# A width-31 depthwise convolution on TensorE: four shifts of 32 channels before, eight shifts of 16 channels and two VectorE block transposes after

### What is the reference?

```python
def _causal_dwconv(buf, v, w):        # buf: 30 previous rows, v: (B, T, C), w: (31, C)
    ext = jnp.concatenate([buf, v], axis=1)
    out = lax.conv_general_dilated(ext, w[:, None, :], window_strides=(1,), padding='VALID',
        dimension_numbers=('NWC', 'WIO', 'NWC'), feature_group_count=v.shape[-1])
    return out, ext[:, ext.shape[1] - (k - 1):]
...
glu = b_val * jax.nn.sigmoid(b_gate)                      # 512 channels
conv_b, nb_b = _causal_dwconv(buf_b[j], glu, conv_b_w[j])
conv_b = conv_b + conv_b_bias[j]
y_b = jax.nn.silu(_layernorm(conv_b, ln_b_gamma[j], ln_b_beta[j])) * jax.nn.silu(b_z)
out = jnp.einsum('bte,ed->btd', jnp.concatenate([y_a, y_b], axis=-1), w_out_even[j])
```

### What does the change do?

The Z buffer holds 16 channels at eight shifts, the even and the odd tokens of a row are kept apart, and each matmul contracts eight shifts into 32 outputs: 16 channels for even and 16 for odd tokens. A block still has 32 matmuls, now of 256 columns (64 for the sample tile): two sides, four steps m, four groups g. Their result lies in the bank with even and odd tokens on different partitions. Two VectorE transposes of 32 x 32 blocks (`lift` from PSUM, `settle` from SBUF to `xb`) put rows and tokens back; ScalarE's `xb_` is gone, `sqb` reads `xb`, and the bias is added in `xbb`, `sqb` and `xc`. `glu` writes even and odd tokens apart, a shift is eight transfers instead of four, the step list has the convolutions and `lnsum` later, and a bank is released by `lift`.

```diff
-SLOTS = {"sum": 1, "gate": 10, "map": 4}
+SLOTS = {"sum": 1, "gate": 10, "map": 4, "conv": 4.5}
...
     elif name == "conv":
-        p.put("ACT", e, "xb", t, *rest)
-        p.put("ACT", e + 3 * f, "sqb", t, *rest)
+        p.put("DVE", e, "lift", t, *rest)
+        p.put("DVE", e + 3.5 * f, "settle", t, *rest)
+        p.put("ACT", e + 8 * f, "sqb", t, *rest)
         if rest[0] % 2:
-            p.put("DVE", e + 4 * f, "xbb", t, *rest)
-            p.put("DVE", e + 7 * f, "sqp", t, *rest)
+            p.put("DVE", e + 7 * f, "xbb", t, *rest)
+            p.put("DVE", e + 12 * f, "sqp", t, *rest)
...
-    c = [("v", t, 0), ("g", t, 0), ("v", t, 1), ("g", t, 1), ("z", t, 0), ("z", t, 1), ("cg", t, 0), ("ax", t, 0), ("conv", t, 0),
-         ("v", t, 2), ("g", t, 2), ("z", t, 2), ("bg", t, 0), ("conv", t, 1), ("az", t, 0), ("v", t, 3), ("g", t, 3), ("z", t, 3),
-         ("cg", t, 1), ("conv", t, 2), ("ax", t, 1), ("bg", t, 1), ("az", t, 1), ("conv", t, 3), ("cg", t, 2), ("ax", t, 2), ("lnsum", t),
-         ("bg", t, 2), ("az", t, 2), ("cg", t, 3), ("ax", t, 3), ("bg", t, 3), ("az", t, 3)]
+    c = [("v", t, 0), ("g", t, 0), ("v", t, 1), ("g", t, 1), ("z", t, 0), ("z", t, 1), ("cg", t, 0), ("ax", t, 0), ("v", t, 2),
+         ("g", t, 2), ("conv", t, 0), ("z", t, 2), ("bg", t, 0), ("az", t, 0), ("conv", t, 1), ("v", t, 3), ("g", t, 3), ("z", t, 3),
+         ("cg", t, 1), ("ax", t, 1), ("conv", t, 2), ("bg", t, 1), ("az", t, 1), ("cg", t, 2), ("ax", t, 2), ("conv", t, 3), ("bg", t, 2),
+         ("az", t, 2), ("cg", t, 3), ("lnsum", t), ("ax", t, 3), ("bg", t, 3), ("az", t, 3)]
...
-    Z = [sb(f"Z{i}", [128, 4, 608], BF16) for i in range(3)]
+    Z = [sb(f"Z{i}", [128, 8, 304], BF16) for i in range(3)]
...
         def conv(t, j):
             zt = Z[c.where("Z", (t, j))]
-            b = take(("conv", t, j), ("sqb", (t, j)))
+            b = take(("conv", t, j), ("lift", (t, j)))
...
-            for m in range(8):
-                for q in range(4):
-                    mm = pe.matmul(flat(t, b[32 * q:32 * q + 32, 0:T(t)]), lhsT=wconv[:, j, m, q, :], rhs=tap(t, zt[:, q, :], 0, 4 * m, 38),
-                                   start=(m == 0), stop=(m == 7), tile_position=(0, 32 * q))
+            half = T(t) // 2
+            for side in range(2):
+                for m in range(4):
+                    for g in range(4):
+                        row = zt[:, 4 * side + g, :]
+                        if t < S:
+                            src, dst = row[:, 4 * m:4 * m + 256], b[32 * g:32 * g + 32, side * 256:side * 256 + 256]
+                        else:
+                            src = row.rearrange("p (s l) -> p s l", l=19)[:, :, 4 * m:4 * m + 4]
+                            dst = b[32 * g:32 * g + 32, side * half:(side + 1) * half].rearrange("p (s l) -> p s l", l=4)
+                        mm = pe.matmul(dst, lhsT=wconv[:, j, m, 4 * side + g, :], rhs=src, start=(m == 0), stop=(m == 3), tile_position=(0, 32 * g))
...
-        def xb_(t, j):
...
         def sqb(t, j):
-            act.wait_ge(*past("pconv", (t, j)))
-            if j > 1:
-                act.wait_ge(*past("sqp", (t, 1)))
-            act.activation(out=wholeb(t, j), in_=bank(("conv", t, j))[:, 0:T(t)], func=AF.Square, bias=pa[:, j, 3:4]).then_inc(*up("sqb", (t, j)))
+            act.wait_ge(*past("settle", (t, j)))
+            act.activation(out=wholeb(t, j), in_=xb(t, j), func=AF.Square, bias=pa[:, j, 3:4]).then_inc(*up("sqb", (t, j)))
...
-            dve.scalar_tensor_tensor(out=tap(t, row, 30, 30, 38), in0=flat(t, x[:, 0:T(t)]), scalar=1.0, in1=flat(t, b[:, 0:T(t)]),
-                                     op0=ALU.add, op1=ALU.mult).then_inc(*up("glu", (t, j)))
+            if t < S:
+                dve.scalar_tensor_tensor(out=row[:, :, 15:271].rearrange("p r n -> p n r"), in0=x.rearrange("p (n r) -> p n r", r=2), scalar=1.0,
+                                         in1=b.rearrange("p (n r) -> p n r", r=2), op0=ALU.add, op1=ALU.mult).then_inc(*up("glu", (t, j)))
...
+        def lift(t, j):
+            dve.wait_ge(*past("pconv", (t, j)))
+            dve.wait_ge(*past("psum", {2: (3, 0, 7), 3: (1, 2, 7)}.get(t, (t, 0, 7))))
+            if j > 1:
+                dve.wait_ge(*past("sqp", (t, 1)))
+            dve.transpose(out=wholeb(t, j).rearrange("p (b h c) -> p h b c", h=2, c=32),
+                          in_=bank(("conv", t, j))[:, 0:T(t)].rearrange("p (h b c) -> p h b c", h=2, c=32)).then_inc(*up("lift", (t, j)))
+
+        def settle(t, j):
+            dve.wait_ge(*past("lift", (t, j)))
+            if t in (2, 3):
+                dve.wait_ge(*past("hn", (3, 0, 7)))
+                dve.wait_ge(*past("sq", (3, 0, 7)))
+            dve.transpose(out=xb(t, j).rearrange("p (b c r) -> p r b c", c=32, r=2),
+                          in_=wholeb(t, j).rearrange("p (b r i) -> p r b i", r=2, i=16)).then_inc(*up("settle", (t, j)))
...
-            n = 540 if t < S else 606
+            n = 268 if t < S else 301
             row = glu_row(t, j)
-            for s in range(4):
-                sp.dma_start(out=Z[i][32 * s:32 * s + 32, :, 0:n], in_=row[:, s:s + n]).then_inc(*up(f"shift{i}", (t, j), 16))
+            for s in range(8):
+                sp.dma_start(out=Z[i][16 * s:16 * s + 16, :, 0:n], in_=row[:, s % 2, s // 2:s // 2 + n]).then_inc(*up(f"shift{i}", (t, j), 16))
```

More of the change, by code:

```diff
@@ L363, in emit @@
     par = din("par", [128, 4 * 6 + 8 * 4])
-    wcv = din("wcv", [128, 128]); cst = din("cst", [128, 32 + 64])
-    sta = din("sta", [128, 4 * 160]); stb = din("stb", [128, 4 * 612]); stp = din("stp", [8, 128, 368])
+    wcv = din("wcv", [128, 256]); cst = din("cst", [128, 32 + 64])
+    sta = din("sta", [128, 4 * 160]); stb = din("stb", [128, 4 * 608]); stp = din("stp", [8, 128, 368])
     stbn = din("stbn", [16, 30, 512])
@@ L385, in emit @@
     stat = [sb("stat0", [128, 8, 512], BF16), sb("stat1", [128, 8, 512], BF16), sb("stat2", [128, 8, 128], BF16)]
-    glu = [sb("glu0", [128, 4, 544], BF16), sb("glu1", [128, 4, 544], BF16)]; glu_s = sb("glu_s", [128, 4, 612], BF16)
-    Z = [sb(f"Z{i}", [128, 4, 608], BF16) for i in range(3)]
+    glu = [sb("glu0", [128, 4, 2, 272], BF16), sb("glu1", [128, 4, 2, 272], BF16)]; glu_s = sb("glu_s", [128, 4, 2, 304], BF16)
+    Z = [sb(f"Z{i}", [128, 8, 304], BF16) for i in range(3)]
     cx = sb("cx", [128, 4, 514]); cx_s = sb("cx_s", [128, 4, 160])
-    wconv = sb("wconv", [128, 4, 8, 4, 32], BF16)
-    wcvs = sb("wcvs", [128, 128])
+    wconv = sb("wconv", [128, 4, 4, 8, 32], BF16)
+    wcvs = sb("wcvs", [128, 256])
     at = [sb(f"at{i}", [128, 512]) for i in range(NAT)]
@@ L397, in emit @@
     onesb = sb("onesb", [128, 128], BF16); c512 = sb("c512", [128, 128], BF16)
-    first16 = sb("first16", [128, 16]); start = sb("start", [128, 2])
+    first16 = sb("first16", [128, 16]); start = sb("start", [128, 2]); bsum = sb("bsum", [128, 2])
     pa = pars[:, 0:24].rearrange("p (j r) -> p j r", r=6)
@@ L450, in glu_row @@
     def glu_row(t, j):
-        return glu[t % 2][:, j, :] if t < S else glu_s[:, j, :]
+        return glu[t % 2][:, j] if t < S else glu_s[:, j]
     def cx_row(t, j):
@@ L851, in twice @@
             act.activation(out=glu_s[:, j, :], in_=glu_s[:, j, :], func=AF.Copy, scale=2.0).then_inc(*up("twice", j))
-        stages = {"square": square, "logexp": logexp, "early": early, "store": store, "twice": twice, "root": root, "th": th, "szb": szb, "xb": xb_, "sqb": sqb, "cgs": cgs, "a0": a0, "sza": sza, "m2": m2,
+        stages = {"square": square, "logexp": logexp, "early": early, "store": store, "twice": twice, "root": root, "th": th, "szb": szb, "sqb": sqb, "cgs": cgs, "a0": a0, "sza": sza, "m2": m2,
                   "lnroot": lnroot, "sln": sln, "hb": hb_, "tg": tg, "ue": ue, "szc": szc}
@@ L903, in wc @@
             dve.wait_ge(*past("half", 0))
-            dve.tensor_tensor(out=wconv[:, j].rearrange("p m q c -> p (m q) c"), in0=csts[:, 0:32].unsqueeze(1).broadcast_to([128, 32, 32]),
-                              in1=wcvs[:, 32 * j:32 * j + 32].unsqueeze(2).broadcast_to([128, 32, 32]), op=ALU.mult).then_inc(*up("wconv", j))
+            dve.tensor_tensor(out=wconv[:, j].rearrange("p m q (r c) -> p (m q r) c", r=2), in0=csts[:, 0:16].unsqueeze(1).broadcast_to([128, 64, 16]),
+                              in1=wcvs[:, 64 * j:64 * j + 64].unsqueeze(2).broadcast_to([128, 64, 16]), op=ALU.mult).then_inc(*up("wconv", j))
         def add(t, n, i):
@@ L922, in glu_ @@
                     dve.wait_ge(*past("gluh", (t - 1, j)))
-                dve.tensor_copy(out=row[:, 0:30], in_=glu_row(t - 1, j)[:, 512:542]).then_inc(*up("gluh", (t, j)))
+                dve.tensor_copy(out=row[:, :, 0:15], in_=glu_row(t - 1, j)[:, :, 256:271]).then_inc(*up("gluh", (t, j)))
                 dve.wait_ge(*past("gluh", (t, j)))
@@ L933, in glu_ @@
                 dve.tensor_scalar(out=gl32s[:, j, :], in0=gl32s[:, j, :], scalar1=0.5, scalar2=None, op0=ALU.mult).then_inc(*up("nbs", j))
```

(41 more changed lines are left out.)

### Where does the old version spend its time?

How to read it: one execution, slowest core, us unless ns; L and a number is a source line. 1 busy time by engine, 2 the same in 40 slices (tenths; PEclk the granted TensorE clock), 3 DMA queues, 4 the chain that set the end, 5 groups by cost and what they waited for, 6 DMA issues and landing times.

```text
span 703.3 us, 14362 instructions; the slowest of 8 cores (699.6 to 703.3 us)
## 1 busy us (share of the span) xinstructions
PE 666.8 (95%) x4060; PEld 320.0 (46%) x4060; DVE 439.8 (63%) x821; ACT 344.8 (49%) x606; POOL 50.1 (7%) x97
## 2 busy tenths in 40 slices
PE   1899999999999999999999999999999999999992
PEld 0334444444444444444445444545544455455440
DVE  3872238864578675477653346894577758855676
ACT  2633337654653423758623335654566533235673
POOL 0110001100010101101000001000001001010000
PEclk9999999999999999999999999999999999999997
DMA  8898689527162357955977999963605455471005
GB/s 193 177 215 179 108 152 171 86 37 121 31 107 45 61 91 175 155 150 90 238 133 189 162 232 156 192 82 69 120 2 91 93 115 105 85 121 33 1 32 243
DMA packets 32699, 85.06 MB, mean 121 GB/s; under 512 B 4832, under 2 KB 17632, under 8 KB 31200
## 3 DMA queue, kind: packets, MB, share of 16 engines
q0 software_dynamic: 13392, 45.85, 40.9%
q1 hardware_dynamic: 17792, 29.23, 16.4%
q10 hardware_dynamic: 1440, 9.06, 3.6%
HBM read 107.50 MB, written 11.86 MB: 170 GB/s over the span
## 4 chain that ended last, share of the span: by engine, by line
PE 82%; DMA 8%; DVE 3%; issue 3%; SPq 2%; ACT 1%; DVEq 1%; ACTq 0%
PE bank L541 26%; PE bank L637 17%; PE bank L646 16%; PE bank L662 7%; PE bank L591 4%; PE bank L652 4%; DMA Z<-glu 3%; DMA h<-xp 3%; PE bank L625 2%; PE bank L551 2%; PE bank L685 2%; DMA Z<-glu_s 1%; SPq L1160 1%; PE bank L672 1%; SPq L520 1%
## 5 line engine op out<-in xcount | busy, mean ns | idle before, releaser
L541 PE MATMUL bank<-rows,wring 128*128 128x512 bf16 (+1 forms) x1248 | 238.7, 346 | 3.0 <-DVE glu L934 1.6
L541 PEld LDWEIGHTS bank<-rows,wring 128*128 128x128 bf16 x1248 | 110.7, 98 | 122.9 <-issue 8.6
L646 PE MATMUL bank<-rows,wring 128*128 128x512 bf16 (+1 forms) x640 | 130.5, 347 | 0.0
L637 PE MATMUL bank<-rows,wring 128*128 128x512 bf16 (+1 forms) x640 | 120.7, 347 | 0.0
L646 PEld LDWEIGHTS bank<-rows,wring 128*128 128x128 bf16 x640 | 58.4, 98 | 62.7
L1124 POOL DMA_DIRECT2D wring<-wts x82 | 44.1, 540 | 586.6 <-PE bank L541 242.7
L1015 DVE TENSOR_TENSOR h<-bank,h 128x512 f32<-128x512 f32 (+1 forms) x80 | 47.6, 609 | 56.4 <-PE bank L637 55.6
L637 PEld LDWEIGHTS bank<-rows,wring 128*128 128x128 bf16 x640 | 56.5, 98 | 57.3 <-issue 1.0
L716 ACT ACTIVATE stat<-h 128x512 bf16<-128x512 f32 (+1 forms) x104 | 56.0, 552 | 48.2 <-DVE h L1027 34.7
L809 ACT ACTIVATE rows<-h 128x512 bf16<-128x512 f32 (+1 forms) x80 | 43.4, 562 | 57.3 <-DVE h L1015 56.3
L1021 DVE SCALAR_TENSOR_TENSOR at<-at,bank 128x512 f32<-128x512 f32 (+1 forms) x80 | 48.3, 604 | 28.4 <-ACT at L814 28.4
(11 more groups left out here) (99 smaller groups left out, 585.4 us busy)
## 6 DMA issues: line engine op xcount, KB each, us to landing
wring<-wts POOLq DMA_DIRECT2D x82, 512.0 KB, 7.6
Z<-glu SPq DMA_DIRECT2D x64, 135.0 KB, 7.2
h<-xp SPq DMA_DIRECT2D x8, 512.0 KB, 18.9
wide<-xp ACTq DMA_DIRECT2D x2, 2048.0 KB, 10.5
y_p<-h ACTq DMA_DIRECT2D x4, 1024.0 KB, 11.4
h<-xp SPq DMA_DIRECT2D x2, 2048.0 KB, 15.2
y_p<-h SPq DMA_DIRECT2D x3, 1024.0 KB, 4.1
Z<-glu_s SPq DMA_DIRECT2D x16, 151.5 KB, 5.5
```

Source lines behind the costliest of these rows:

```text
L541: mm = pe.matmul(b[:, 0:T(t)], lhsT=wt(t, chunk, k), rhs=src[:, k, 0:T(t)], start=(k == 0), stop=(k == 7))
L637: mm = pe.matmul(b[:, 0:T(t)], lhsT=wt(t, chunk, k), rhs=yc(t)[:, k, 0:T(t)], start=(k == 0), stop=(k == 7))
L646: mm = pe.matmul(b[:, 0:T(t)], lhsT=wt(t, (f"gate{l}", oc), k), rhs=hb(t)[:, k, 0:T(t)], start=(k == 0), stop=(k == 7))
```

### How long did it take before?

| | before |
|---|---|
| time, median of 3 runs | 705.86 us (705.32 to 708.25) |
| span of the profiled execution, slowest core | 703.3 us (cores: 699.6 to 703.3) |
| TensorE matmul busy | 666.8 us (95%) |
| VectorE busy | 439.8 us (63%) |
| ScalarE busy | 344.8 us (49%) |
| granted TensorE clock, mean of a core | 0.992 to 0.994 |
| DMA moved | 85.06 MB, 32,699 packets |

### What was predicted before the run?

The prediction took TensorE, busy for 95% of the span, as the bound: 705.9 us less 14.7 for the convolution plus 5 for waits gives 696.2, recorded as 696.5 us, range 690.0 to 706.0.

### Faster or slower?

Change in run time: +2.8%.

The changed kernel takes 726.49 us (median) against 706.28 us for the kernel before in the same series: the ratio is 1.0283, with a 95% interval of 1.0258 to 1.0307. The forecast was 696.5 us. The median is over four executions; one of them (748.17 us) was slow, with two cores of one die at a clock of 0.94, and the ratio leaves it out.

What follows compares the result with a forecast made beforehand.

Steps and rivals of the forecast that it cites:

- What bounds the kernel.: TensorE, busy for 95% of the span, sets the time; what leaves it shortens the run unless a new wait appears.
- The convolution, 14.7 us less.: Prompt convolution blocks: halved columns take each from 1.84 to 0.92 us on TensorE, 14.7 us over sixteen; sample blocks count nothing.
- the 17.5 ns that the prediction took from the sample blocks: Sample convolution blocks: 0.56 us for 32 matmuls, possibly set by issue; the new prompt block's 0.92 us stays above it.
- VectorE gains two passes a block and ScalarE loses one: Convolution blocks: VectorE's added passes cost about 1.3 us a block, some 20 us for the prompt tiles.
- VectorE's new work mostly hides, as it is busy for 63% of the span.: VectorE: its some 20 us of added work mostly hides, except around the layer-norm sums.
- I charge 5 us for these waits: Layer-norm sums placed three chunks later and shift transfers landing later: 5 us of waits, an estimate.
- The strongest way to the other side: Banks freed in order through VectorE's queue: 20 us of TensorE waits against 14.7 gained, 711 us; chance of slower 0.14.

Runs made afterwards that it cites:

- the first experiments: The changed kernel with dense glu, the kernel before with the alternating write, and dense glu with the old step list; one chip: 708.43, 727.41 and 716.51 us.

### Why was the prediction wrong?

The forecast was 696.5 us and the kernel took 726.5, 2.8% above the kernel before. The main cause is glu, the VectorE instruction that gates the convolution's input and writes the row from which the shift transfers copy. It now writes even and odd tokens alternately to two runs 544 bytes apart, and takes 2.47 us instead of 0.69 in each of the 16 prompt blocks. Put alone into the kernel before, this write made it 2.56% slower (1.0231 to 1.0282); with the same elements written densely in the changed kernel the ratio fell from 1.0283 to 0.9987. In us, the write cost some 21 and the rest of the change 12.7, against 13.6 that the convolution gave back.

- *What bounds the kernel.* That TensorE bounds it, and that what leaves it shortens the run unless a new wait takes it back, held. The new wait was the result.
- *The convolution, 14.7 us less.* Nearly right: a prompt block of 32 matmuls went from 1.84 to 0.99 us, where 0.92 was forecast, and 16 of them give 13.6 us. The 31 ns a matmul stayed above the 17.5 ns that the prediction took from the sample blocks as a bound of issue. (That figure mixes a length of 2.40 us with a start-to-start time of 1.84 us; with the length of 1.91 us it is 15 ns, and nothing changes.)
- *"VectorE gains two passes a block and ScalarE loses one", some 20 us in all.* This is the main step that failed. The two transposes were sized well (0.73 and 0.71 us against 1.3 for the pair). But the list of VectorE's new work left out glu: its new way of writing stood at nothing, without a reason. Glu still makes one pass over 512 elements; only its output pattern changed, and it was priced as before, at 0.69 us. It took 2.47 us and added 28.2 us to VectorE, more than both prompt transposes (23.0).
- *VectorE's new work mostly hides, as it is busy for 63% of the span.* It did not. The share said nothing of this: glu empties the PSUM bank of one projection, and TensorE comes back to it as the six banks rotate. TensorE's waits for glu rose from 2.0 to 17.6 us, in pieces of about 2 us, and the clock fell behind them: in 3 us just behind one such wait it was 0.55 and a 512-column matmul took 0.45 us instead of 0.22. The two parts, 20.8 us idle and 14.8 us of lowered clock, exceed the 13.6 us gained. Most of the idle part, 15.6 us, is glu's.
- *"I charge 5 us for these waits": late shift transfers and VectorE's products around the layer-norm sums.* The places named were right, the size was not. With glu dense the waits for shifts were 7.3 us (2.4 before the change), for the product that empties the bank of the projection bg 4.3 us (0.9) and for the inputs of the sums 2.0 us (none), and all of the convolution's gain but 0.13% (0.9 us) was gone: about 12.7 us instead of 5, part of it in lowered clock. With both transposes left out and four longer transfers in place of eight the ratio was 0.9885; each of the two is worth 3 to 4 us, and some 5.5 us were not taken apart. With the write made dense and nothing else the kernel is where it was before the change, not at 696.
- *The strongest way to the other side: 711 us, if each of the 20 blocks costs TensorE 1 us of waiting for a transpose, a bank or a late shift.* The mechanism, banks freed late in VectorE's queue, is what happened, through glu and not through a transpose. The scenario counted idle time (its 20 us are near the 20.8 measured, which is luck, as glu's own time was not in it) and not the 14.8 us of lowered clock behind it.

The prediction's terms add up to 696.2 us and went on record as 696.5; that is nothing beside the 30 us that were missed.

Why the write is slow is not settled by these runs, but they bound it. The dense variant reads every second 4-byte element of SBUF and PSUM and takes 689 ns, and the second transpose writes 4-byte elements 8 bytes apart in 706 ns. Only the 2-byte writes that jump at every element take 2418 to 2472 ns, 4.7 to 4.8 ns an element where the dense write takes 1.3. The Trainium skill, "Advanced Engine Details and Errata", section SBUF Cachelines, states 16-byte lines and "Need at least two hits on a cacheline to absorb SRAM access latency". The trace agrees as far as it goes: of 4-byte elements 8 bytes apart two share a line, and they cost nothing extra, and at 544 bytes apart no two in a row do, at 3.6 times the time. No run varied the distance or the size of the element alone.

### What carries over to other kernels?

When a diff changes only the access pattern of an instruction, price it anew: look at how far apart consecutive elements of each operand fall, the output above all, and, as here, try the stride on the 4-byte reads instead of the 2-byte writes (0.69 us instead of 2.47). On a kernel whose TensorE is 95% busy, read a new wait as its length and the lowered clock behind it; here 20.8 us of idle time came with 14.8 us of slower matmuls. And a gain of TensorE time needs its feeders to keep pace: eight transfers a shift and two more VectorE passes took back some 7 of the convolution's 13.6 us, even after the loss was undone.

### What did the runs show of the hardware?

The queue of SyncE took the same time to issue a shift transfer at either size. For the prompt tiles' transfers before the change and then after it, the shortest, median and longest issue in ns are:

```profile
L1160 SPq DMA_DIRECT2D Z<-glu x64: 547/603/2014, 28.4 to 430.8; - x64
```

```profile
L1182 SPq DMA_DIRECT2D Z<-glu x128: 546/599/2812, 30.8 to 458.1; - x128
```

The median is 603 ns for 135.0 KB and 599 ns for 67.0 KB, and 644 ns for the 134.0 KB of the four longer transfers with dense glu. Half the bytes did not halve the issue, so twice as many keep the queue for twice as long.

The granted clock also took a value between the two levels with no idle time ahead of it. In the kernel with dense glu, four longer transfers and no transposes, core 4, where it runs gate projections without a break:

```profile
290.00:300.00 10.00, 10.00 (x48) 4.57 (x47) 8.07 (x13) 4.16 (x8) 0.00 (x0) 1.00 0.76 200
300.00:305.00 5.00, 5.00 (x23) 2.15 (x21) 4.14 (x7) 2.97 (x5) 0.00 (x0) 0.91 0.42 115
305.00:310.00 5.00, 5.00 (x20) 2.07 (x19) 2.75 (x4) 2.23 (x4) 0.00 (x0) 0.81 0.02 3
310.00:315.00 5.00, 5.00 (x20) 2.07 (x19) 1.88 (x4) 4.35 (x6) 0.53 (x1) 0.81 0.61 93
```

TensorE is busy without a break and runs at 0.81 for some 15 us, and again from 325 us; in the traces of the kernels before and after that stretch is at 1.00. The Trainium skill, "TensorE: Matmul & The Clock Gate", section Seeing it yourself, states that a peak-current limiter can take a whole die to 13/16 of the clock, which is 0.81. The trace agrees: from 300 to 340 us all four cores of that die had 0.86. It is not bound to this kernel. In the same 40 us one die of the kernel with dense glu had 0.94 to 0.95 and one die of the kernel before with the alternating write 0.96, both on the chip of the first experiments. On the two chips of the experiments the unchanged kernel, too, had mean clocks of 0.979 to 0.988 on the cores 0 to 3 in its executions without a slow die, against 0.992 to 0.994 in its profiled run of the first series. How much of the convolution's missing gain this took was not tried.
